# A hybrid transformer layer on eight cores: projections in float32 straight from the landing buffer, on halves of the columns

**Profiler page.** The page is one execution under the profiler, slowest core; times in us unless marked ns, Lnnn a source line. Parts: engine busy times, 40 slices in busy tenths (PEclk is TensorE's granted clock), DMA queues, the critical chain, the costliest instruction groups (busy, mean ns, idle before and its releaser), DMA issues. The chain is left out here.

```text
span 236.3 us, 2241 instructions; the slowest of 8 cores (231.8 to 236.3 us)
## 1 busy us (share of the span) xinstructions
PE 183.5 (78%) x730; PEld 138.6 (59%) x730; DVE 190.0 (80%) x186; ACT 119.3 (51%) x157; POOL 128.6 (54%) x73
## 2 busy tenths in 40 slices
PE   0899859999999999996694965597668299459860
PEld 0487737886688888875452843355445187259630
DVE  3479765663655995579899999999999999999782
ACT  2553440424379659687941248095407522905662
POOL 2028587950013748474993729449916980854401
PEclk9988886888888888886979899679979869958995
DMA  6998999999999996899976999898759800006802
GB/s 120 298 286 202 301 213 120 347 263 341 358 310 341 291 343 162 239 268 328 306 206 200 249 293 340 240 330 287 255 169 257 298 0 0 0 0 144 347 0 44
DMA packets 26232, 53.72 MB, mean 227 GB/s; under 512 B 2627, under 2 KB 5228, under 8 KB 26220
## 3 DMA queue, kind: packets, MB, share of 16 engines
q1 hardware_dynamic: 26220, 53.58, 76.4%
HBM read 53.30 MB, written 0.27 MB: 227 GB/s over the span
## 5 line engine op out<-in xcount | busy, mean ns | idle before, releaser
L1132 PE MATMUL ps<-w_hi,h_own 128*128 128x512 f32 (+1 forms) x66 | 29.9, 455 | 12.0 <-DVE w_lo L828 11.3
L1132 PE MATMUL ps<-h,h_own 128*128 128x512 f32 (+1 forms) x46 | 23.0, 500 | 15.0 <-DVE h L828 15.0
L828 DVE TENSOR_TENSOR w_lo<-raw,w_hi 128x1024 fp32r<-128x1024 f32 x18 | 29.2, 1627 | 5.5 <-ACT w_hi L604 5.4
L490 POOL TENSOR_TENSOR w_lo<-raw,w_hi 128x1024 fp32r<-128x1024 f32 x9 | 26.8, 2987 | 10.3 <-ACT w_hi L604 10.2
L604 ACT ACTIVATE w_hi<-raw 128x1024 fp32r<-128x1024 f32 x24 | 25.1, 1052 | 9.4 <-PE ps L1128 4.4
L1133 PE MATMUL ps<-w_lo,h_own 128*128 128x512 f32 (+1 forms) x66 | 27.6, 420 | 0.0
L828 DVE TENSOR_TENSOR h<-raw,h 128x1024 fp32r<-128x1024 f32 x13 | 25.1, 1945 | 1.4 <-ACT h L604 1.3
L1132 PEld LDWEIGHTS ps<-w_hi,h_own 128*128 128x128 f32 x66 | 14.9, 226 | 18.1 <-DVE w_lo L828 14.7
L1132 PEld LDWEIGHTS ps<-h,h_own 128*128 128x128 f32 x46 | 11.3, 245 | 20.4 <-DVE h L828 18.3
L1133 PE MATMUL ps<-h,h_own 128*128 128x512 f32 (+1 forms) x46 | 21.6, 470 | 0.0
L604 ACT ACTIVATE h<-raw 128x1024 fp32r<-128x1024 f32 x17 | 17.8, 1052 | 3.1 <-PE ps L1133 2.4
(11 more groups left out here) (238 smaller groups left out, 497.8 us busy)
## 6 DMA issues: line engine op xcount, KB each, us to landing
raw<-in_w_up SPq DMA_DIRECT2D x16, 512.0 KB, 6.8
raw<-in_w_in SPq DMA_DIRECT2D x9, 512.0 KB, 16.0
raw<-in_w_gate SPq DMA_DIRECT2D x9, 512.0 KB, 10.1
raw<-in_w_down SPq DMA_DIRECT2D x7, 512.0 KB, 7.9
raw<-in_w_out SPq DMA_DIRECT2D x5, 512.0 KB, 15.5
prob<-in_w_gate SPq DMA_DIRECT2D x5, 512.0 KB, 6.5
v<-in_w_in SPq DMA_DIRECT2D x4, 512.0 KB, 12.5
pT<-in_w_down SPq DMA_DIRECT2D x4, 512.0 KB, 10.3
```

What stands on the lines that cost most here:

```text
L490: pool.tensor_tensor(lo_of(i), raw_of(("w", i)), hi_of(i).bitcast(F32), ALU.subtract)\
L828: dve.tensor_tensor(lo_of(i), raw_of(("w", i)), hi_of(i).bitcast(F32), ALU.subtract)\
L1132: pe.matmul(dst, both, mv[0], start=start, stop=False)
```

**Old kernel.**

- time, median of 3 runs: 236.46 us (234.77 to 237.23)
- span of the profiled execution (slowest core): 236.3 us
- spans of the 8 cores: 231.8 to 236.3 us
- TensorE (PE) busy: 183.5 us, 78%
- VectorE (DVE) busy: 190.0 us, 80%
- ScalarE (ACT) busy: 119.3 us, 51%
- GpSimd (POOL) busy: 128.6 us, 54%
- moved by DMA: 53.72 MB, mean 227 GB/s
- mean granted TensorE clock of this core: 0.840

**Task.**

```python
h = rms_norm(x, norm_mix)                         # x: 512 tokens x 1024
q, k, v, u, z = split(h @ w_in, 5)                # w_in: 1024 x 2560, each part 512 wide
y_b = moba_attention(q, k, v, rel_bias)           # 8 heads of 64, causal, relative bias
y_a = gelu(u) * (w_spatial @ layer_norm(gelu(z)) + b_spatial)   # mixed over 128 positions
x = x + concat(rms_norm(y_b), rms_norm(y_a)) @ w_out            # w_out: 1024 x 1024
h = rms_norm(x, norm_ffn)
x = x + (silu(h @ w_gate) * (h @ w_up)) @ w_down  # 1024 x 2816, 1024 x 2816, 2816 x 1024
out = rms_norm(x, norm_final)                     # all float32
```

**Change tried.** The kernel is written anew around one list of loads and one landing buffer of 29 x 1024 columns. Keys and values are computed together, one 128-row piece of the features after the other, still with three float32r matmuls for each product; the split features of a piece are kept for only two pieces at a time, and the last 128 tokens are copied out for z. z keeps the split too. The weights of q, u, the output projection, gate, up and down are no longer split: plain float32 matmuls read them where they landed. These have a stationary operand of 64 columns (the 64 tokens) and come in twos: one half of the weight's columns goes to output partitions 0 to 63, the other half to 64 to 127. Gate and up are computed for all 2816 inner columns before silu, and then transposed in three chunks. Transfers of gate and up are whole rows, 1.4 MB each. A place in the landing buffer is free once the matmuls on it are done.

The core of the diff:

```diff
+for _k in range(KT):
+    LOADS += [("x", _k, SEQ), ("kv", _k, D)]
+LOADS += [("q", _j, D) for _j in range(4)]
+LOADS += [("uz", _k, D) for _k in range(KT)]
+LOADS += [("b", _f, D) for _f in range(4)]
+LOADS += [("a", _f, D) for _f in range(4)]
+for _k in K_ORDER:
+    LOADS += [("g", _k, D_FF), ("up", _k, D_FF)]
+LOADS += [("d", _c, 2 * D) for _c in range(FT)]
+LOAD_OF = {what[:2]: r for r, what in enumerate(LOADS)}
...
+RING = 29 * D
...
-            def split_hi(i):
...
-                    a.activation(hi_of(i), raw_of(("w", i)), ACT.Copy).then_inc(w_hi_ready, 1)
...
+                a.activation(h[:, k % 2, 0, :], raw("x", k), ACT.Copy, scale=gain[:, k:k + 1]).then_inc(h_hi, 1)
+                wait_landed(a, "kv", k)
+                a.activation(w_hi[:, k % 2, :], raw("kv", k), ACT.Copy).then_inc(hi_ready, 1)
+                square(k)
...
+            def low(k):
+                wait_h_hi(dve, k)
+                dve.scalar_tensor_tensor(out=h[:, k % 2, 1, :], in0=raw("x", k), scalar=gain[:, k:k + 1],
+                                         in1=h[:, k % 2, 0, :].bitcast(F32), op0=ALU.mult, op1=ALU.subtract)\
+                   .then_inc(h_lo, 1)
+
+            def w_low(k, cols_, n):
+                dve.wait_ge(hi_ready, n)
+                dve.tensor_tensor(w_lo[:, k % 2, cols_], raw("kv", k)[:, cols_], w_hi[:, k % 2, cols_].bitcast(F32),
+                                  ALU.subtract).then_inc(lo_ready, 1)
+
...
+            def split3(dst, st, mv, start, stop):
 
                 pe.matmul(dst, st[0], mv[0], start=start, stop=False)
                 pe.matmul(dst, st[0], mv[1], start=False, stop=False)
                 return pe.matmul(dst, st[1], mv[0], start=False, stop=stop)
...
-            def mm2(dst, both, mv, start, stop):
-
-                pe.matmul(dst, both, mv[0], start=start, stop=False)
-                return pe.matmul(dst, both, mv[1], start=False, stop=stop)
...
+            for k in range(KT):
+                hh = [h[:, k % 2, part, :] for part in range(2)]
+                ww = [w_hi[:, k % 2, :], w_lo[:, k % 2, :]]
...
+                        last = split3(ps[:, f, :], (ww[0][:, cols_], ww[1][:, cols_]), hh, False, k == KT - 1)
...
+                for tile in range(TT):
+                    cols_ = slice(tile * P, (tile + 1) * P)
+                    last = split3(ps[:, 4 + tile, :], (hh[0][:, cols_], hh[1][:, cols_]),
+                                  (ww[0][:, HALF:D], ww[1][:, HALF:D]), k == 0, k == KT - 1)
...
+            def queries_and_u(k):
+                wait_landed(pe, "q", k // 2)
+                wait_landed(pe, "uz", k)
+                pe.wait_ge(own_ready, 3 * k + 1)
+                wq = raw("q", k // 2)[:, k % 2 * HALF:(k % 2 + 1) * HALF]
+                last = pe.matmul(ps[0:OWN, 2, :], h_own[:, k, :], wq, start=k == 0, stop=k == KT - 1)
+                if k % 2:
+                    last.then_inc(w_used, 1)
+                return pe.matmul(ps[OWN:P, 2, :], h_own[:, k, :], raw("uz", k)[:, 0:HALF], start=k == 0,
+                                 stop=k == KT - 1)
...
+            def positions(k):
...
+                split3(ps[:, 3, :], (hz[:, k, 0, :], hz[:, k, 1, :]), (z_hi[:, k % 4, :], z_lo[:, k % 4, :]), k == 0,
+                       k == KT - 1).then_inc(w_used, 1)
...
+            def project_out(kind, yT, bank):
+                for f in range(4):
+                    wait_landed(pe, kind, f)
+                    for n in range(2):
+                        last = pe.matmul(ps[n * OWN:(n + 1) * OWN, bank, :], yT[:, f, :],
+                                         raw(kind, f)[:, n * HALF:(n + 1) * HALF], start=f == 0, stop=f == 3)
+                    last.then_inc(w_used, 1)
...
-                    i = UNIT[kind, (b, j)]
-                    w = tiles_of(i)
-                    wait_split(pe, i)
-                    for kk in range(rows):
-                        k = rows * j + kk
-                        if kind == "g" and b == 0:
-                            pe.wait_ge(h2_lo, 1 + k // 4)
-                        last = mm2(ps[:, bank + b % 2, 0:n * P], own(h2_own, k), (w[0][:, kk, :], w[1][:, kk, :]),
-                                   k == 0, k == KT - 1)
-                    last.then_inc(w_used, 1)
...
+            def inner(kind, k, j, bank):
+                c0, n = CHUNKS[j]
+                for s in range(2):
+                    last = pe.matmul(ps[s * OWN:(s + 1) * OWN, bank + j, 0:n], h2[:, k % 4, k // 4, :],
+                                     raw(kind, k)[:, s * HALF_FF + c0:s * HALF_FF + c0 + n], start=k == K_ORDER[0],
+                                     stop=k == K_ORDER[-1])
...
+            def down(c):
+                wait_landed(pe, "d", c)
+                for s in range(2):
+                    for q in range(2):
                         for n in range(2):
...
+                            at = s * D + n * HALF + q * 256
+                            last = pe.matmul(ps[n * OWN:(n + 1) * OWN, OUT_BANK[q], 0:256],
+                                             actT[:, c, s * OWN:(s + 1) * OWN], raw("d", c)[:, at:at + 256],
+                                             start=False, stop=c == FT - 1 and s == 1)
```

More of the change, by code:

```diff
@@ L69 @@
[L69 to L92, removed]
@@ L140 @@
[L140 to L151, removed]
@@ new lines, with _places, _met @@
+RING = 29 * D
+OUT_BANK = [7, 3]
+def _places():
+    places, at = [], 0
+    for _, _, n in LOADS:
+        if at + n > RING:
+            at = 0
+        places.append((at, at + n))
+        at += n
+    return places
+PLACE = _places()
+def _met(r):
+    a, b = PLACE[r]
+    return [LOADS[e] for e in range(r) if PLACE[e][0] < b and a < PLACE[e][1]]
+W_BEFORE = [max([USED[w[:2]] for w in _met(r) if w[0] != "x"], default=0) for r in range(len(LOADS))]
+X_BEFORE = [max([w[1] + 1 for w in _met(r) if w[0] == "x"], default=0) for r in range(len(LOADS))]
@@ L544, in _ @@
                 .then_inc(wsp_masked, 1)
-            for i in range(UNIT["z", 0], UNIT["u", 1]):
-                split_lo(i)
+            pool.wait_ge(ms_x_ready, 2)
+            pool.tensor_tensor(rs_x, ms_x, half[:, 0:6], ALU.pow).then_inc(rs_x_ready, 1)
             pool.wait_ge(z_var, 1)
@@ new lines, in split_z @@
+            def split_z(k):
+                a.wait_ge(w_used, USED["kv", 6 + k % 4 // 2] if k < 4 else USED["uz", k - 4])
+                wait_landed(a, "uz", k)
+                a.activation(z_hi[:, k % 4, :], raw("uz", k)[:, HALF:D], ACT.Copy).then_inc(z_hi_ready, 1)
+            split_z(0)
+            split_z(1)
+            for f in range(PAIRS):
+                a.wait_ge(k_done, f + 1)
+                a.activation(kT[:, f, :], ps[:, f, :], ACT.Copy).then_inc(k_out, 1)
+            a.wait_ge(rs_x_ready, 1)
@@ new lines, in _ @@
+            a.wait_ge(diag_ready, TT)
+            a.wait_ge(rs_spread, 1)
+            a.activation(z_act, ps[:, 3, :], ACT.Gelu_apprx_tanh, scale=rs_x[:, 3:4]).then_inc(z_gelu, 1)
+            a.activation(u_act, ps[OWN:P, 2, :], ACT.Gelu_apprx_tanh, scale=rs_x[OWN:P, 4:5]).then_inc(u_gelu, 1)
+            for g in range(PAIRS):
+                take_turned(g)
+            a.wait_ge(yb_ready, 1)
+            a.activation(yb_sq[:, :, :], ps[:, 0, 0:256].rearrange("p (f n) -> p f n", f=4), ACT.Square)\
+             .then_inc(yb_sq_ready, 1)
@@ new lines, in _ @@
+            w_low(0, slice(HALF, D), 2)
+            dve.wait_ge(rel_made, 1)
+            dve.tensor_copy(rel_row, ps[0:HEADS, 7, 0:REL]).then_inc(rel_ready, 1)
+            for k in range(1, KT):
+                low(k)
+                w_low(k, slice(0, D), k + 2)
+                dve.wait_ge(sq_ready, k + 1)
+                if k > 1:
+                    dve.wait_ge(sq_added, k - 1)
+                first = sq[:, 0, :] if k == 1 else sq_sum[:, :]
+                dve.tensor_tensor(sq_sum[:, :], first, sq[:, k % 2, :], ALU.add).then_inc(sq_added, 1)
@@ L1078, in _ @@
-            for b in range(1, FBLOCKS):
-                split_through(UNIT["g", (b, block_tiles(b) - 1)] + LEAD[b])
-                add_turned(b - 1, 0)
-                add_turned(b - 1, 1)
-                split_through(UNIT["u2", (b, 0)] + LEAD[b])
-                product(b - 1)
-                split_through(UNIT["u2", (b, 1)] + LEAD[b])
-                act_rest(b - 1)
-            split_through(UNIT["d", 4 * (FBLOCKS - 3)] + END["add"])
-            add_turned(FBLOCKS - 1, 0)
-            add_turned(FBLOCKS - 1, 1)
@@ L1089, in _ @@
-            split_through(UNIT["d", 4 * (FBLOCKS - 3)] + END["product"])
-            product(FBLOCKS - 1)
-            split_through(UNIT["d", 4 * (FBLOCKS - 3)] + END["rest"])
-            act_rest(FBLOCKS - 1)
-            split_through(NU - 1)
-            for n in range(2):
-                dve.wait_ge(last_lo, n + 1)
-                dve.tensor_tensor(xres[0:OWN, halves[n]], ps[0:OWN, n, :], lo_row[0:OWN, halves[n]], ALU.add)\
-                   .then_inc(last_step, 1)
```

(225 more changed lines are left out.)

1195 lines of the change are left out of this document (341 added, 854 removed).

**Outcome.** Change in run time: -20.9%.

The kernel after takes 186.76 us (median of 4 runs, 185.49 to 188.19) against 236.32 us before (median of 4 runs, the earlier three among them): ratio 0.7915, 95% interval 0.7857 to 0.7973. That is 50 us less, inside the predicted range.

What follows compares the result with a forecast made beforehand. Splits were taken to bound gate, up and down before, with transfers a floor of about 185 us after. 236 - 34 + 5 - 15 = 192 us, plus a little for the filling landing buffer, gave 194 us, range 183 to 216.

Steps and rivals of the forecast that it cites:

- The splits bound gate, up and down: Gate, up and down before: projections wait for splits; from 125 to 225 us VectorE busy 97.5 of 100 us, TensorE 71.
- A pair on different output partitions costs as much as one matmul: Plain float32 matmuls: the two of a pair run side by side, so a pair costs 1.0 us; called the likeliest case.
- the strongest doubt: All 82 pairs: no overlap, 2.0 us each, adding 82 us, kernel about 270 us; slower by over 1% given 0.20.
- Gate, up and down: 100 us before, 71 after: Gate, up, down: 66 pairs take 66 us instead of 100, 34 less; about 5 come back for silu, product, first transpose.
- the sum: Whole kernel: 236 - 34 + 5 - 15 = 192 us, before the small addition for the landing buffer filling during attention.
- Everything ahead of it: 125 us before, 110 after: Start through attention, queries, u, output projection and z: ends at 110 us instead of 125, 15 us less.
- The floor by transfers, 185 us: Whole kernel: 53.7 MB at 318 GB/s are 169 us; with start and last norm about 185 us.
- the two terms, 29 and 15 us: Savings in the forecast: gate, up and down 34 us less with about 5 back; everything ahead of them 15 less.

**Why the prediction was right, and where terms of its sum were not.**

The main cause of the result is that the weights of gate, up and down are no longer split, and that the plain float32 matmuls that replace the split ones cost no more, because the two of a pair run side by side on different output partitions. Both halves are needed, and each was shown by a run. With nearly all splits of these weights in the kernel before cut to an eighth and all else kept, it took 202.2 us instead of 236.7: 34.5 of the 50 us. With both matmuls of each pair of the kernel after on the same output partitions it took 232.4 instead of 186.8 us, almost the time of before. The two numbers are not shares of one sum: the short splits leave out work that the old matmuls need, and the pairs are what lets the new matmuls do without that work at no more time. The granted clock is not behind the first number: in the same execution a core at 0.80 took 81.4 us for gate, up and down, against 119.7 before.

- **The splits bound gate, up and down.** Right. In the kernel before, VectorE was busy 114.2 of the 118 us from 110 to 228 us and TensorE 85.4, and TensorE waited 30.3 us for splits. In the kernel after it waits there for none.
- **A pair on different output partitions costs as much as one matmul.** This was the assumption that no row showed, and the strongest doubt. Right: the records of the two halves start 0.01 us apart, and the 192 records of gate and up take 38.5 us where no wait interrupts them (in the run without the transfer of the up weights), 76.2 us on the same partitions. The price was put at 1.0 us for a pair; it is 0.86 us, because the granted clock is 1.00 where pairs follow each other without waits, and not the mean of 0.84 that the kernel before had.
- **Gate, up and down: 100 us before, 71 after.** Wrong at both ends, and by nearly the same amount. The window from 125 to 225 us was taken for the stage, but the first gate matmul starts at 109.0 us and the last down one ends at 228.7: 119.7 us. After, it is 84.3 us, 13 more than the sum of 66 for the pairs and 5 for silu and transposes. The matmuls were sized somewhat high rather than low (60.4 us for the whole stage, gap included, when the up weights are not transferred). The step that failed is the wait for transfers, which the sum put at nothing in this stage: 17 us, and between the waits a TensorE at a mean granted clock of 0.87 from 110 to 150 us. Without the transfer of the up weights the kernel took 162.4 us, 24.4 less.
- **Everything ahead of it: 125 us before, 110 after.** The difference of 15 us is right (15.1), both ends are off by 16 us. The sum was 8 us of start, 50 of keys and values, 16 of queries, u and output projection, 6 of z and 30 of the attention's chain. The start took 8.0 us, keys and values were done at 55.3 us and queries and u at 63.6, and the rest takes 30.3 us to 93.9. Those 30 us already hold z (6 us) and the output projection (8 us), which the sum added once more.
- **The floor by transfers, 185 us.** Near the 186.8 us, but no floor: it took 318 GB/s from one stretch, while 276 GB/s moved from 10 to 60 us and 339 to 344 from 100 to 150. At 340 GB/s throughout, the same sum gives an estimate of 174 us. It named the bound of the kernel after in its last stage, which the sum then did not use.
- **The last norm** became 2.1 us shorter, which was not in the sum.

So 194 us was near 186.8 in part by luck: a stage put 13 us too short and one put 16 us too long made up for each other. As differences the two terms, 29 and 15 us, stand against 35.4 and 15.1.

The 15 us ahead of gate were not taken apart by a run. The traces show that it is nearly all busy time of TensorE: 96.4 us in the first 109 us before, 82.1 us in the first 94 after. On the same partitions the pairs of this stage cost 14.2 us more. The granted clock (0.85 up to 54 us and 0.81 from there to 94 us before, 1.00 and 0.96 after) can explain only a part: in the kernel before with short splits, a core with 0.94 and 0.96 in these stretches began gate at 106.8 us instead of 109.0. What that core still lacked to 1.00 was not measured.

How much of the splits' price was their amount, and how much their sharing between two engines, was measured in part. With the splits of gate, up and down put back into the kernel after as work that nothing reads, and VectorE making all low parts, gate and up took 58.6 us, 1 us more than without, and the whole kernel 207.1 us. With GpSimd taking 5 of 12, as before the change, they took 77.2 us and the whole kernel 232.6. A kernel before whose low parts are made by VectorE alone was not tried, so how much of its own time the sharing cost stays open.

**What to carry to other kernels.**

A matmul with a stationary operand of 64 columns leaves room for a second one. Put two of them next to each other in the order, on output partitions 0 to 63 and 64 to 127, and the second is free (38.5 against 76.2 us for the same 192 records); then plain float32 matmuls can beat two float32r ones plus the work of splitting. Keep the two halves alternating, and check in the timeline that their starts coincide.

Before you move elementwise work from VectorE to GpSimd, look at the durations of VectorE's records where both run: here 70 subtractions took VectorE 79.4 us, and 41 of them 96.8 us while GpSimd made the other 29. Each one handed over took at most 1.2 us off VectorE and on average lengthened the others by more.

Take the borders of a stage from its first and last instruction, not from a round window, and compare the sum with the transfers at the rate that a full stretch shows: when the engines are relieved, the transfers are what is left.

**What the runs showed of the hardware that was not expected.**

- **Matmuls on different output partitions pass each other in the order.** With all matmuls of queries (partitions 0 to 63) ahead of all those of u (64 to 127), the first record of u starts at 61.7 us and the last of queries at 63.0 us, three places of 0.43 us later. With six records of one half, then six of the other, for each block of gate or up weights, the 192 records took 54.7 us. If only the record on each side of a border could overlap, 11 of 12 places would remain, 16 * 11 places of 0.39 us on average or 69 us.
- **VectorE and GpSimd block each other.** The subtraction of two operands in SBUF, 128 x 1024 float32, takes 1.21 to 1.23 us on VectorE alone and up to 3.41 us beside one of GpSimd. The Trainium skill has the mechanism in "SBUF — State Buffer", section "Who interferes with whom": a VectorE instruction with two inputs in SBUF contends with a GpSimd instruction that reads SBUF, and the pair of ports that they share is an exclusive lock. The traces agree: in the kernel before, a VectorE subtraction that starts at 117.74 us lasts 3.40 us, 2.19 us more than alone, and the GpSimd subtraction in progress (116.69 us, 3.37 us long) has 2.32 us left at that moment.
- **The granted clock is not set by how busy TensorE is alone.** In the kernel before, core 4 shows 0.81 from 54 to 94 us, in each 10 us stretch of it, with TensorE busy 40.0 of 40 us, which is neither of the two levels (1.2 and 2.4 GHz); after, the slowest core shows 1.00, the level of 2.4 GHz, from 10 to 60 us with 50.0 of 50 us busy, and so do all eight cores in 10 us stretches from 10 to 60 us. What makes the difference was not tested.
